# A two-way gated recurrence processed head by head, both directions in one product per level

## What was changed

One pass per head replaces one per direction. At each level the key side of both directions goes into one full-length buffer (left halves of the blocks forwards, right halves backwards), and the query side into another. One product of these for each chunk then holds the entries of both directions, and one mask picks both. The diagonal adds both directions' products in PSUM; values times `att` runs once per head. The four buffers `x` form a ring of two levels, where three buffers formed a ring of three. Keys and cumulated decays of even heads move to the region that holds the saved activations otherwise. A head's work on TensorE begins with its own output gate; the next head's backward forget projection comes after the values, and the forward one ahead of them. On the weight queue the backward forget tile moves behind the values.

```diff
-    k, [[w_src[...]] for h in range(HG_HEADS) for s in (1, 0, 3, 2, 4)],
+    k, [[w_src[...]] for h in range(HG_HEADS) for s in (1, 0, 2, 3, 4)],
...
-            def level(n, l):
-                pe.wait_ge(x_ready, NL * n + l + 1)
-                v = x[:, buffer(n, l), :]
-                d, m = units[n][1], LEVELS[l]
-                whole = 2 * m < P
-                rows = slice(0, P) if whole else slice(d * m, (d + 1) * m)
-                columns = slice(0, P) if whole else slice((1 - d) * m, (2 - d) * m)
...
+            def diagonal(h):
+                pe.wait_ge(k_ready, unit(h, 1) + 1)
+                pe.wait_ge(q_scaled, h + 1)
+
+                def both(out, c):
+                    for d in range(2):
+                        last = pe.matmul(out, x_tokens(keys(h, d))[:, c * P:(c + 1) * P], q[:, h % 2, c * P:(c + 1) * P],
+                                         start=d == 0, stop=d == 1)
+                    return last
+
+                chunk_job((h, "diagonal"), range(T // P), both)
+
+            def level(h, l):
+                pe.wait_ge(x_ready, NL * h + l + 1)
+                still, moving = keys_side(h, l), queries_side(h, l)
+                chunk_job((h, "level", l), range(T // P), lambda out, c: pe.matmul(
+                    out, still[:, c * P:(c + 1) * P], moving[:, c * P:(c + 1) * P], start=True, stop=True))
...
+            pe.sem_inc(made[0], 1)
+            for piece in (ZF1, V0, V1):
+                front(0, piece)
+            fill(AHEAD)
+            for piece in (ZB0, ZB1, QUERY):
+                front(0, piece)
+            for h in range(HG_HEADS):
+                front(h, GATE)
+                turned_keys(h, 0)
+                if h:
+                    sum_of_squares(h - 1)
+                diagonal(h)
+                level(h, 0)
+                state_products(h, 0)
+                level(h, 1)
+                turned_keys(h, 1)
+                fill(("mid", h))
+                level(h, 2)
+                carried(h, 0)
+                state_products(h, 1)
+                front(h + 1, ZF0)
+                front(h + 1, ZF1)
+                level(h, 3)
+                front(h + 1, V0)
+                carried(h, 1)
+                front(h + 1, V1)
+                level(h, 4)
+                front(h + 1, ZB0)
+                front(h + 1, ZB1)
+                level(h, 5)
+                front(h + 1, QUERY)
+                level(h, 6)
+                fill(("end", h))
+                pe.wait_ge(selected, h + 1)
                 for c in range(T // P):
                     last = pe.matmul(o_ps[:, c * P:(c + 1) * P], vals[:, h % 2, CCH + c, :], att[:, c * P:(c + 1) * P],
+                                     start=False, stop=True, skip_group_check=True)
                 last.then_inc(o_made, 1)
...
+                dve.tensor_tensor(left, mid_f, left_f, ALU.subtract)
+                dve.tensor_tensor(right, mid_b, right_b, ALU.subtract).then_inc(sub_done, 1)
+                left, right = halves_of(queries_side(h, l), m)
+                dve.tensor_tensor(left, left_b, mid_b, ALU.subtract)
+                dve.tensor_tensor(right, right_f, mid_f, ALU.subtract).then_inc(sub_done, 1)
...
+                for d in range(2):
+                    side = halves_of(keys_side(h, l), LEVELS[l])[d]
+                    dve.tensor_tensor(side, side, halves_of(x_tokens(keys(h, d)), LEVELS[l])[d], ALU.mult)
+                dve.wait_ge(exp_done, 2 * (NL * h + l) + 2)
+                side = queries_side(h, l)
+                dve.tensor_tensor(side, side, q[:, h % 2, :], ALU.mult).then_inc(x_ready, 1)
...
-                dve.copy_predicated(queries(att), mask, queries(banks(job))).then_inc(read[slot(job)[0]], 1)
+                dve.copy_predicated(by_chunk(att), mask, by_chunk(banks(job))).then_inc(read[slot(job)[0]], 1)
...
+            for h in range(HG_HEADS):
+                weigh(h, 0)
+                weights_lo(h, GATE)
+                diagonal(h)
+                weigh(h, 1)
+                key_distance(h, 1)
+                select(h, 0)
+                subtract(h, 2)
+                chain_states(h, 0)
+                decayed_queries(h, 0)
+                decayed_keys(h, 1)
+                if h:
                     finish(h - 1)
+                select(h, 1)
+                weigh(h, 2)
+                subtract(h, 3)
+                take_fill(("mid", h))
+                select(h, 2)
+                weigh(h, 3)
+                chain_states(h, 1)
+                decayed_queries(h, 1)
+                subtract(h, 4)
+                select(h, 3)
+                softplus(h + 1, 0)
...
```

More of the change, by code:

```diff
@@ L2845, in stage_hgrn @@
     q = take(2, T)
-    keys, b = take(2, TT), take(2, TT)
-    x = take(3, T)
+    odd_keys, odd_b = take(2, TT), take(2, TT)
+    x = take(4, T)
     att, qh = take(T), take(T)
@@ L2852, in stage_hgrn @@
     states = take(T // CHUNK, P)
-    state0 = take(P)
-    chunk_decay = take(NCH)
     root = take(T)
+    state0 = k.masks[:, 1, 0, :]
+    chunk_decay = k.masks[:, 1, 1, 0:NCH]
+    even_keys = [scratch_x(k)(d * TT, TT) for d in range(2)]
+    even_b = [scratch_x(k)(11 * T // 2 + d * TT, TT) for d in range(2)]
     mix = k.ar(B_MIX, KD, T)
     NL = len(LEVELS)
-    units = [(h, d) for h in range(HG_HEADS) for d in range(2)]
-    last_unit = len(units) - 1
-    stream = k.recurrent_weights
@@ L2878, in stage_hgrn @@
-    jobs = [(0, "front", piece) for piece in PIECES[0]] + [(-1, "fill", 0)]
-    for n, (h, d) in enumerate(units):
-        def front_of_next(*pieces):
[L2881 to L2887, removed]
@@ L2888, in stage_hgrn, with keys, b, unit @@
-    jobs.append((last_unit + 1, "ss", 0))
+    LAST_UNIT = 2 * LAST_HEAD + 1
+    def keys(h, d):
+        return odd_keys[:, d, :] if h % 2 else even_keys[d]
+    def b(h, d):
+        return odd_b[:, d, :] if h % 2 else even_b[d]
+    def unit(h, d):
+        return 2 * h + d
+    stream = k.recurrent_weights
+    ZF0, ZF1, ZB0, ZB1, V0, V1, QUERY, GATE = "zf0", "zf1", "zb0", "zb1", "v0", "v1", "q", "g"
+    TILE = {ZF0: 0, ZF1: 0, V0: 1, V1: 1, ZB0: 2, ZB1: 2, QUERY: 3, GATE: 4}
+    def tile_of(h, piece):
+        return 5 * h + TILE[piece]
@@ new lines, in stage_hgrn @@
+    AHEAD = "ahead"
+    FILL = {AHEAD: (0, 0, T), ("mid", 0): (1, 0, 3 * P), ("end", 0): (1, 3 * P, 6 * P), ("mid", 1): (1, 6 * P, T),
+            ("end", 1): (2, 0, 2 * P), ("mid", 2): (2, 2 * P, 4 * P), ("end", 2): (2, 4 * P, 6 * P), ("mid", 3): (2, 6 * P, T)}
+    jobs = [(0, "front", ZF0), (0, "front", ZF1), (0, "front", V0), (0, "front", V1), (AHEAD, "fill"),
+            (0, "front", ZB0), (0, "front", ZB1), (0, "front", QUERY)]
+    for h in range(HG_HEADS):
+        def front_of_next(*pieces):
+            return [(h + 1, "front", piece) for piece in pieces] if h < LAST_HEAD else []
+        jobs += [(h, "front", GATE), (h, "kt", 0, 0), (h, "kt", 0, 1)] + ([(h - 1, "ss")] if h else []) + \
+                [(h, "diagonal"), (h, "level", 0), (h, "kv", 0, 0), (h, "kv", 0, 1), (h, "level", 1),
+                 (h, "kt", 1, 0), (h, "kt", 1, 1), (("mid", h), "fill"), (h, "level", 2), (h, "kv", 1, 0), (h, "kv", 1, 1)] + \
+                front_of_next(ZF0, ZF1) + [(h, "level", 3)] + front_of_next(V0, V1) + [(h, "level", 4)] + \
+                front_of_next(ZB0, ZB1) + [(h, "level", 5)] + front_of_next(QUERY) + [(h, "level", 6)] + \
+                ([(("end", h), "fill")] if h < LAST_HEAD else [])
@@ L2950, in _, with front @@
         def _(pe):
-            def front(n, piece):
-                if not has(n, piece):
+            def front(h, piece):
+                if h > LAST_HEAD:
                     return
-                job, tile = (n, "front", piece), tile_of(n, piece)
+                job, tile = (h, "front", piece), tile_of(h, piece)
                 stream.ready(pe, tile)
@@ L2992, in sum_of_squares, with turned_keys, state_products @@
-            def sum_of_squares(n, h):
-                pe.wait_ge(sq_done, h)
-                job = (n, "ss", 0)
+            def turned_keys(h, d):
+                pe.wait_ge(kh_ready, unit(h, d) + 1)
+                for i, chunks in enumerate((range(8), range(8, NCH))):
+                    chunk_job((h, "kt", d, i), chunks, lambda out, c: pe.transpose(out, kh[:, c, :], k.ident[:, :]))
+            def state_products(h, d):
+                pe.wait_ge(kt_done, 2 * unit(h, d) + 2)
+                pe.wait_ge(v_done, 2 * h + 2)
+                for i, chunks in enumerate((range(8), range(8, NCH))):
+                    chunk_job((h, "kv", d, i), chunks, lambda out, c: pe.matmul(
+                        out, kh_t[:, c, :], vals[:, h % 2, c, :], start=True, stop=True))
@@ L3010, in fill @@
                               lambda s, kt, j: k.hT[:, s, kt, CTX + spans[j][0]:CTX + spans[j][1]], KD)\
                     .then_inc(made[slot(job)[0]], 1)
[L3013 to L3043, removed]
@@ L3044, in _, with carried @@
+            def carried(h, d):
```

(147 more changed lines are left out.)

339 lines of the change are left out of this document (122 added, 217 removed).

## The computation

```python
def hg_forget(z, lb):
    k = (1.0 - lb) * jax.nn.sigmoid(-z)
    logf = jnp.log(jnp.maximum(lb + (1.0 - lb) * jax.nn.sigmoid(z), TINY))
    return k, logf

def step(s, inp):                  # one chunk of one head
    qc, kc, vc, gc = inp
    b = jnp.cumsum(gc, axis=2)
    inter = jnp.einsum('bhtk,bhkv->bhtv', qc * jnp.exp(b), s)
    diff = b[:, :, :, None, :] - b[:, :, None, :, :]
    decay = jnp.where(causal, jnp.exp(jnp.minimum(diff, 0.0)), 0.0)
    scores = jnp.einsum('bhtk,bhtsk,bhsk->bhts', qc, decay, kc)
    intra = jnp.einsum('bhts,bhsv->bhtv', scores, vc)
    ...
def hgrn2_bidir(q, v, k_f, k_b, lf_f, lf_b, s0_f, s0_b):
    o_f = gla_chunk_scan(q, k_f, v, lf_f, s0_f)
    o_b = flip(gla_chunk_scan(flip(q), flip(k_b), flip(v), flip(lf_b), s0_b))
    return o_f + o_b
...                                # then o * rsqrt(mean(o*o)) * norm_g * silu(gate)
```

## Baseline

| what | before |
|---|---|
| time, median of 3 runs | 2602.84 us (2599.14 to 2603.51) |
| the profiled execution: its time, its span | 2599.3 us, 2597.6 us |
| PE busy over the span | 2484.4 us (96%) |
| DVE busy | 1622.0 us (62%) |
| ACT busy | 886.6 us (34%) |
| mean granted TensorE clock | 0.992 of full speed |
| the changed stage | about 1310 to 1762 us of the span |

### One profiled run, no edit

How to read it: one execution, slowest core, us unless ns; L and a number is a source line. 1 busy time by engine, 2 the same in 40 slices (tenths; PEclk the granted TensorE clock), 3 DMA queues, 4 the chain that set the end, 5 groups by cost and what they waited for, 6 DMA issues and landing times. The chain is left out here.

```text
span 2597.6 us, 39539 instructions
## 1 busy us (share of the span) xinstructions
PE 2484.4 (96%) x16809; PEld 1336.3 (51%) x16809; DVE 1622.0 (62%) x2112; ACT 886.6 (34%) x1061; POOL 26.8 (1%) x60
## 2 busy tenths in 40 slices
PE   7999889999999999999999999979989999999997
PEld 4457664444444444444767776764434444444443
DVE  6688747544444443645477878786766777774243
ACT  5118316332233232323354544452332222222121
POOL 0010000010000000000000000000000000000000
PEclk9999999999999999999999999999999999999999
DMA  9127563111111124343210000021101211113442
GB/s 328 31 73 235 192 212 131 33 49 49 48 48 48 48 77 111 106 120 130 56 31 18 25 26 25 18 97 50 33 17 52 61 49 48 48 55 106 112 112 87
DMA packets 302918, 207.37 MB, mean 80 GB/s; under 512 B 11296, under 2 KB 298174, under 8 KB 302143
## 3 DMA queue, kind: packets, MB, share of 16 engines
q1 hardware_dynamic: 301910, 205.08, 26.3%
q10 hardware_dynamic: 873, 0.32, 0.1%
HBM read 191.22 MB, written 13.64 MB: 79 GB/s over the span
## 5 line engine op out<-in xcount | busy, mean ns | idle before, releaser
L200 PE MATMUL ps<-hT,arena 128*128 128x512 bf16 (+1 forms) x6240 | 1337.3, 376 | 13.3 <-DVE hT L705 4.9
L200 PEld LDWEIGHTS ps<-hT,arena 128*128 128x128 bf16 x6240 | 609.1, 98 | 739.0 <-issue 17.1
L1917 PE MATMUL ps<-arena 128*128 128x512 bf16 x2112 | 458.7, 379 | 3.0 <-DVE arena L1899 3.0
L1917 PEld LDWEIGHTS ps<-arena 128*128 128x128 bf16 x2112 | 206.3, 98 | 252.2 <-DVE arena L1899 5.3
L2170 DVE SCALAR_TENSOR_TENSOR arena<-ps,vec,arena 128x945 f32<-128x945 f32 (+2 forms) x176 | 215.1, 1222 | 70.1 <-ACT arena L2156 50.7
L2137 DVE SCALAR_TENSOR_TENSOR arena<-ps,vec,arena 128x1023 f32<-128x1023 f32 (+1 forms) x88 | 106.8, 1276 | 177.8 <-ACT arena L2127 177.8
L1899 DVE TENSOR_TENSOR arena<-hT,arena 128x2816 bf16<-128x2816 f32 (+2 forms) x44 | 93.7, 2157 | 164.8 <-ACT arena L1893 164.6
L1893 ACT ACTIVATE arena<-hT 128x2816 bf16<-128x2816 f32 (+2 forms) x44 | 77.8, 1798 | 240.1 <-DMA hT<-w_down_dram 112.6
L2988 PE MATMUL ps<-arena 128*128 128x128 f32 (+1 forms) x896 | 103.2, 272 | 21.6 <-DVE arena L3309 21.6
L2084 DVE TENSOR_TENSOR arena<-hT,arena 128x2048 bf16<-128x2048 f32 x44 | 100.9, 2292 | 28.1 <-ACT arena L2051 27.8
L2988 PEld LDWEIGHTS ps<-arena 128*128 128x128 f32 (+1 forms) x896 | 98.5, 187 | 25.6 <-DVE arena L3309 24.0
(11 more groups left out here) (421 smaller groups left out, 2468.9 us busy)
## 6 DMA issues: line engine op xcount, KB each, us to landing
xT<-ada_w_dram SPq DMA_DIRECT2D x24, 1024.0 KB, 5.9
hT<-w_up_dram SPq DMA_DIRECT2D x44, 512.0 KB, 5.0
hT<-ffn_up_dram SPq DMA_DIRECT2D x44, 512.0 KB, 5.0
hT<-w_down_dram SPq DMA_DIRECT2D x30, 704.0 KB, 7.1
hT<-ffn_down_dram SPq DMA_DIRECT2D x30, 704.0 KB, 6.9
arena<-w_in_dram SPq DMA_DIRECT2D x33, 512.0 KB, 3.9
xT<-w_mod_dram SPq DMA_DIRECT2D x16, 1024.0 KB, 6.1
arena<-w_mod_dram SPq DMA_DIRECT2D x8, 1024.0 KB, 19.2
```

The source lines that it names most:

```text
L200: last = pe.matmul(out, lhs(a, kt), rhs(b, kt, i), start=start and kt == 0 and (a, b) == (0, 0), stop=stop and kt == n_k - 1 and (a, b) == ...
L1917: last = pe.matmul(self.bank(u), self.part(u, a, kt), self.g[:, b, kt, cols], start=kt == 0 and (a, b) == (0, 0), stop=kt == FT - 1 and (a ...
```

## Timing with the edit

New time over old: 1.0109, so slower.

| what | before | after |
|---|---|---|
| time, median | 2600.99 us (4 runs, 2598.31 to 2603.51) | 2628.40 us (4 runs, 2626.53 to 2633.59) |
| the profiled execution: its time, its span | 2599.3 us, 2597.6 us | 2633.59 us, 2631.9 us |
| the stage, from the first product of head 0's values to the first product of the next stage | 463.7 us | 493.7 us |

The change makes the kernel 27.4 us slower: ratio 1.0109, 95% interval 1.0089 to 1.0128. The profiled executions differ by 34.3 us, as that of the kernel after is the slowest of its four. Of this, 30.0 us lie in the stage (493.7 - 463.7); what follows takes 843.8 us before and 843.5 after. The other 4.6 us lie ahead of the stage, where TensorE does the same work in both kernels: the same product begins that much later.

A forecast was written before the change was run, and what follows sets the result against it. TensorE was taken to bound the changed stage, with VectorE near it. Three heads gave 21 us, the last head and the start net 7: 28 us in all, 2602.8 - 28 = 2575 us, between 2560 and 2600.

The forecast's parts named there:

- The removed work: Level products and values times att: 48 us and another 8 go, 56 us or 14 per head.
- VectorE's work: Whole stage: VectorE keeps nearly all of its work, about 89 us per head against 90.5 before.
- The masked copies: On VectorE: 28 copies of 1,024 columns should cost what 56 of 512 do, 890 ns each.
- The step that failed: Per head: 8 us more TensorE idle than the present 4, so a period near 103 us, 7 less.
- VectorE's overload between level 0 and the next forward forget projection: From level 0 to that projection: TensorE has an estimated 20 us of work, VectorE about 35 us.
- The granted clock: TensorE's products: the prediction names no clock term and counts level products at 0.122 us a record.
- The period before: A head's mid-stage before the change, taken as 110 us, with TensorE busy for 105.9 and VectorE for 90.5.
- The start and the last head: Stage ends: last pass some 80 us instead of about 100, head 0 about 13 us later; net 7 us gained.
- The other side: Slower case: waits grow by over 14 us a head, 17 us more idle, 2615 us; chance of slower 0.12.
- the 55.4 us: Present waits, listed with 21.6 us under weighed inputs and masked copies, expected to grow in the slower case.

## Afterwards

### Why the prediction was wrong

The main cause of the measured 27.4 us more is the order in which the changed kernel gives TensorE and VectorE their work. The next head's backward forget projection comes behind the values, and the head's gate comes at its beginning, where TensorE needs no filler. VectorE then starves during TensorE's long projections (behind the gate it works for 1.3 of 12.6 us), and TensorE during VectorE's long stretches (idle for 8.7 of the 22.6 us after it). With both forget projections first the time fell from 27.4 to 9.6 us above before; with the gate also moved behind the first state products it fell to 1.2 us below, which is no difference (ratio 1.0000, 0.9989 to 1.0011). The same halved products, in another order, lose nothing against the old kernel, and gain nothing either.

Point by point:

- **The removed work was sized rightly.** The trace has 448 records of level products where it had 896, and half of those of values and `att`: 56 us less at full-clock rates. VectorE's work did not grow (368.7 to 351.2 us in the stage). The masked copies were cheaper than forecast: 28 of 1,024 columns at 1,300 ns take 36.4 us, where 56 of 512 columns at 890 ns took 49.9.
- **The step that failed is what the new waits cost per head.** The prediction let 8 of the 14 us that each head saves go into new idle time of TensorE, put nothing for slower products behind it, and took 103 us from one head's end to the next. Measured were 11.5 us more idle (15.6 against 4.1), about 9 us of lengthened products, and a period of 120 us, against 113 before. On the waits, two things were missing. It looked for VectorE's overload between level 0 and the next forward forget projection only. It did not follow what hangs on the backward one: a stretch across the seam of two heads in which VectorE is busy for 28.2 of 28.7 us, because that projection comes last but one. And it did not ask which PSUM pairs are free, of the three over which all TensorE jobs take turns: the state products hold two until VectorE is through with the chain of states that it computes from them, and the only job behind them had shrunk from 10 us to 2.
- **The granted clock was a term put at nothing.** After the longer of these waits it fell to 0.5, and the products of values and `att` took 3.8 us instead of 2.05. Of the period's 17 us over the forecast, TensorE's lengthened products make up about 9: 104.5 us busy, where 109.1 - 14 = 95.1 were due. But products that only filled the waits and held the clock at 1.00 mid-stage brought 11.7 us in all, where 39 us of lengthening stood in the stage. They ran over the waits by 2.7 us a head or more, so the clock cost at least that. The lengthening counts on the clock of the engine that sets the end, and there TensorE often was not. The Trainium skill, in "TensorE: Matmul & The Clock Gate", Part 1, says that the throttled state is the default and that activity releases it; by that rule, waits breed slow products, and this trace agrees (clock 0.72 in the 22.6 us in which TensorE was idle for 8.7).
- **The period before was read too short.** Two stretches of 55 us were taken for a head; from end to end a head took 113.2 us. So TensorE needed 95 us a head after the change and not the 92 of the prediction, which is another 3 of the 17 us.
- **The start and the last head were mis-sized.** Together they were to give 7 us and cost 15. The start was put at 13 us later: head 0 closed 20.2 us later in the stage, with a gate and a second forget projection ahead of its first level and with the same waits. The last head was to save about 20 us and saved 5.3 (83.1 against 88.4); the estimate of 100 us for its predecessor was too high.
- **What halving the products is worth in this order** was measured by computing each level product twice: 48.8 us more of TensorE work cost 19.1 us. The rest went into waits (20 us less idle) and into a higher clock (0.94 instead of 0.90). So the larger part of the expected gain had gone off the critical path.
- **The other side was seen, but its time was too low.** It was given as 17 us more idle per head and 2615 us, without the clock and without the late start. The idle time grew by less, 11.5 us a head. Of the waits that it expected to grow, the 55.4 us are VectorE's for level products and no idle time of TensorE's; they fell to 33.5 us.

Not every single edit helped, and three made no difference that is clear of the noise. With the gate behind level 0 the time was 4.4 us higher, as the chain of states then waited for its products; with the backward decayed keys ahead of the chain it was the same (1.2 us); with the gate ahead of the backward turned keys it was 2.3 us lower, as the gate waited for the PSUM pairs itself. In both gate moves the start of head 0 lost its cover and waited 14.4 us instead of 4.0 for its first decayed keys, while the next heads became shorter (116.4 instead of 120.0 us with the gate ahead of the backward turned keys). The shares of the two edits that worked (17.8 and 10.7 us) hold for that order of making them; the gate move without the forget move was not tried in that place. Even the better order doesn't turn the 56 us into a gain: TensorE is idle for 58.1 us of its stage (458.9 - 400.8), against 27.1 before. Which job would fill that was not tried, nor what the ring of two levels, where the old kernel had three buffers, costs by itself.

### What to carry to other kernels

When two engines are nearly equally loaded, taking work from one is worth only what it still holds up; here 19 of 48 us. Before merging two streams into one, list for each long job what waits for it and what the other engine can do meanwhile: put first the job with the longest tail of work on the other engine, and put long independent jobs behind those that lock shared buffers. Here a gap on TensorE was paid again in its clock, so count a new wait of several microseconds with the products behind it. And look at the first head by itself: a move that shortens each head can take the cover from a wait at the start.

### What the runs showed of the hardware

- A masked copy from PSUM of 128x1024 in whole chunks took 1,300 ns; one of 128x512, every second block of a chunk, took 890 ns. Merging two halves saved 480 ns a pair.
- In the changed kernel, after waits of 3.2 to 6.5 us for VectorE, TensorE computed at a granted clock of 0.5, the lower level (1.2 of 2.4 GHz), and 16 records of values times `att` took 3.8 us; with identity products in these waits it stayed at 1.00 mid-stage and they took 2.05. Shorter waits did both: behind 2.3 us the 16 records of a level took 3.65 us in one head and 2.02 in another, and with both forget projections first and the gate moved, a fill of 24 records behind 3.2 us took 2.78 us, as at full clock.
- The gate, moved by one place in TensorE's order, changed which engine waited but hardly the sum, as shorter heads were paid for at the start of head 0: at the head's beginning, behind level 0 and behind level 1, with the backward forget projection still behind the values, the time was 2628.4, 2631.4 and 2625.6 us.
